# Weights of attention and of the second FFN copied to bf16 in DRAM ahead of their loads, and one variance product moved

**Profiler page.** One profiled execution on the slowest core, in us unless ns is written; L12 is line 12 of the kernel. 1 busy time (PEld: TensorE's weight loads), 2 busy tenths in 40 slices (PEclk: granted clock), 3 DMA queues, 4 the chain that ended last, 5 costly groups with the idle time before them and its releaser, 6 DMA issues.

```text
span 3843.9 us, 68271 instructions; the slowest of 8 cores (3824.0 to 3843.9 us)
## 1 busy us (share of the span) xinstructions
PE 3631.3 (94%) x24363; PEld 1802.7 (47%) x24363; DVE 1726.8 (45%) x2947; ACT 1857.0 (48%) x2373; POOL 64.8 (2%) x107
## 2 busy tenths in 40 slices
PE   4999988999999999778999999999999999999998
PEld 1444433444444444445555555655554444444443
DVE  4877753544434444253453525242145433333433
ACT  2466652332223332456778798999991211122221
POOL 0000000000000000000000000000000000000000
PEclk9999999999999999999999999999989999999998
DMA  9646569312333335745636354546756101111101
GB/s 223 195 128 191 192 141 228 124 57 70 110 99 110 99 70 132 180 115 146 170 82 160 94 144 118 145 103 147 141 142 161 44 12 56 55 55 55 56 6 61
DMA packets 151830, 443.59 MB, mean 115 GB/s; under 512 B 15264, under 2 KB 67680, under 8 KB 135776
## 3 DMA queue, kind: packets, MB, share of 16 engines
q1 hardware_dynamic: 125664, 345.40, 30.7%
q0 software_dynamic: 25840, 93.82, 12.1%
HBM read 363.50 MB, written 127.14 MB: 128 GB/s over the span
## 4 chain that ended last, share of the span: by engine, by line
PE 85%; DMA 6%; DVE 4%; issue 2%; ACT 1%; SPq 1%; DVEq 0%; POOL 0%; ACTq 0%; POOLq 0%
PE pair L758 15%; PE pair L743 15%; PE pair L734 15%; PE pair L1251 10%; PE pair L328 7%; PE pair L1277 5%; PE pair L1340 3%; PE pair L337 3%; PE pair L1331 3%; PE pair L1336 2%; PE pair L1326 2%; PE pair L1256 2%; DMA ADAF<-w_adaT 1%; DMA Win<-conv_in 1%; PE pair L1285 1%
## 5 line engine op out<-in xcount | busy, mean ns | idle before, releaser
L1418 ACT ACTIVATE PT<-pair 128x1024 bf16<-128x1024 f32 (+1 forms) x1088 | 1037.8, 997 | 220.1 <-PE pair L1251 115.1
L806 ACT ACTIVATE SL<-pair 128x512 f32<-128x512 f32 x352 | 207.5, 590 | 1090.4 <-PE pair L734 1082.4
L743 PE MATMUL pair<-Hf,Wu 128*128 128x512 bf16 x2816 | 668.4, 380 | 15.6 <-DMA Wu<-w_up 15.6
L734 PE MATMUL pair<-Hf,Wg 128*128 128x512 bf16 x2816 | 666.2, 379 | 0.0
L758 PE MATMUL pair<-Gt,Wd 128*128 128x512 bf16 x2816 | 614.7, 381 | 12.2 <-DVE Gt L867 7.0
L1251 PE MATMUL pair<-Q,KA 68*128 68x512 bf16 x1792 | 545.9, 386 | 24.8 <-DMA Q<-gqd 15.9
L867 DVE TENSOR_TENSOR Gt<-pair,SL 128x512 bf16<-128x512 f32 x352 | 243.0, 691 | 621.0 <-PE pair L743 525.0
L743 PEld LDWEIGHTS pair<-Hf,Wu 128*128 128x128 bf16 x2816 | 276.1, 98 | 349.9 <-issue 19.5
L758 PEld LDWEIGHTS pair<-Gt,Wd 128*128 128x128 bf16 x2816 | 276.2, 98 | 348.1 <-issue 18.4
L734 PEld LDWEIGHTS pair<-Hf,Wg 128*128 128x128 bf16 x2816 | 276.1, 98 | 333.6 <-issue 2.9
L1277 PEld LDWEIGHTS pair<-VA,PT 128*128 128x128 bf16 x7168 | 337.6, 98 | 189.2 <-issue 24.6
(11 more groups left out here) (173 smaller groups left out, 3021.2 us busy)
## 6 DMA issues: line engine op xcount, KB each, us to landing
ADAF<-w_adaT SPq DMA_DIRECT2D x72, 512.0 KB, 4.8
AXf<-axs SPq DMA_DIRECT2D x64, 512.0 KB, 5.8
ADA<-w_adaT SPq DMA_DIRECT2D x40, 512.0 KB, 12.5
Hf<-hs SPq DMA_DIRECT2D x16, 1024.0 KB, 7.5
axs<-AXf SPq DMA_DIRECT2D x32, 512.0 KB, 5.6
AXf<-axs POOLq DMA_DIRECT2D x16, 1024.0 KB, 13.5
axs<-AXf POOLq DMA_DIRECT2D x16, 1024.0 KB, 5.9
out<-AXf SPq DMA_DIRECT2D x32, 512.0 KB, 3.1
```

The costliest lines, as they stand in the source:

```text
L734: ins = pe.matmul(fbank(l, "g", t, f)[:, :], Wg[:, f, kc * 128:(kc + 1) * 128], h[:, kc, :], start=(kc == 0), stop=(kc == KC - 1))
L743: ins = pe.matmul(fbank(l, "u", t, f)[:, :], Wu[:, f, kc * 128:(kc + 1) * 128], h[:, kc, :], start=(kc == 0), stop=(kc == KC - 1))
L1418: act.activation(out=PT[i % 4][:, 0:w], in_=pair[i % 2][:, 0:w], func=AF.Exp).then_inc(m_exp, 1)
```

**Timings so far.**

| | before |
|---|---|
| time, median of 3 runs | 3851.93 us (3843.33 to 3858.31) |
| the profiled execution: its own time | 3845.02 us |
| its span, slowest core | 3843.9 us |
| spans of the 8 cores | 3824.0 to 3843.9 us |
| PE busy | 3631.3 us, 94% |
| DVE busy | 1726.8 us, 45% |
| ACT busy | 1857.0 us, 48% |
| DMA queue of GpSimd (q0) | 93.82 MB, 12.1% |
| DMA queue of SyncE (q1) | 345.40 MB, 30.7% |
| chain that ended last | PE 85%, DMA 6%, DVE 4% |

**Computes.**

```python
for l in range(DEPTH):                       # DEPTH 2, D 1024, S 4096, 16 heads, D_FF 2816
    sh1, sc1, g1, sh2, sc2, g2 = split(silu(c) @ w_ada[l] + b_ada[l], 6)
    h = x * (1 + sc1) + sh1
    if l < 1:
        y = short_conv_mixer(h, conv_w_in, conv_w, conv_w_out)
    else:
        k, v, log_fcum = shared_kv(x, c, w_ada_kv, b_ada_kv, w_k, w_v, w_f, b_f)
        y = forgetting_attention(h, w_q, k, v, log_fcum, w_o)   # causal, logits + F[t] - F[s]
    x = layer_norm(ALPHA * x + g1 * y, ln1_g[l], ln1_b[l])
    h = x * (1 + sc2) + sh2
    y = (silu(h @ w_gate[l]) * (h @ w_up[l])) @ w_down[l]
    x = layer_norm(ALPHA * x + g2 * y, ln2_g[l], ln2_b[l])
return x
```

**Modification.** Seven DRAM buffers in bf16 are new. After the loads for the first FFN, GpSimd issues 44 transfers from DRAM to DRAM that convert the weights of attention and of the second FFN; they are spread over tiles 1 to 6 of the first FFN, and all are waited for before the loads of attention. The later loads of these weights read the bf16 copies. In tile c = 1 of attention the side products stand in another order: "var" of tile 0 comes behind the second k projection, and the steps on VectorE that follow it are spread up to six units beyond the start of tile 2 where they ended two units ahead of it.

```diff
--- before.py
+++ after.py
@@ -63,6 +63,13 @@
     Qd = nc.dram_tensor("qd", [D, S], BF16).ap()
     Gk = nc.dram_tensor("gkd", [NH, 4, S], BF16).ap()
     Gq = nc.dram_tensor("gqd", [NH, 4, S], BF16).ap()
+    CWK = nc.dram_tensor("cwk", [8, 128, KC * 128], BF16).ap()
+    CWV = nc.dram_tensor("cwv", [2, 128, KC * 512], BF16).ap()
+    CWQ = nc.dram_tensor("cwq", [8, 128, KC * 128], BF16).ap()
+    CWO = nc.dram_tensor("cwo", [8, 128, KC * 128], BF16).ap()
+    CWG = nc.dram_tensor("cwg", [NFC, 128, KC * 128], BF16).ap()
+    CWU = nc.dram_tensor("cwu", [NFC, 128, KC * 128], BF16).ap()
+    CWD = nc.dram_tensor("cwd", [8, 128, NFC * 128], BF16).ap()
     Vd = nc.dram_tensor("vd", [8, 128, S // 128 * 132], BF16).ap()
 
     pair = [nc.alloc_psum_tensor("pair%d" % i, [128, 1024], F32) for i in range(4)]
@@ -1046,6 +1053,7 @@
     m_mn = sem("m_mn")
     m_aout = [sem("m_aout%d" % i) for i in range(2)]
     m_hout = sem("m_hout")
+    pre_out = sem("pre_out")
 
     LAG = 3
     units = []
@@ -1109,9 +1117,12 @@
         if c + 1 < NT:
             if c > 1:
                 out_ += [("f", c + 1, 0)] + [("v", c + 1, n) for n in range(4)]
-            out_ += [("k", c + 1, 0), ("var", c - 1, 0), ("q", c + 1, 0)]
-            out_ += [("v", c + 1, n) for n in range(4, 8)]
-            for n in range(1, JIT):
+            if c == 1:
+                out_ += [("k", 2, 0), ("q", 2, 0)] + [("v", 2, n) for n in range(4, 8)] + [("k", 2, 1), ("var", 0, 0), ("q", 2, 1)]
+            else:
+                out_ += [("k", c + 1, 0), ("var", c - 1, 0), ("q", c + 1, 0)]
+                out_ += [("v", c + 1, n) for n in range(4, 8)]
+            for n in range(2 if c == 1 else 1, JIT):
                 out_ += [("k", c + 1, n), ("q", c + 1, n)]
         else:
             out_ += [("var", c - 1, 0)]
@@ -1670,7 +1681,7 @@
             for x, at_ in enumerate(calm(i + 1, begin["var", c, 0] - 2, 16)):
                 dve_at[at_].append(("cen" if x % 2 == 0 else "sqs", c, x // 2))
         elif kind == "var":
-            end = base[c + 2] - 2 if c + 2 < NT else begin["var", c, 0] + 30
+            end = base[c + 2] + (6 if c == 0 else -2) if c + 2 < NT else begin["var", c, 0] + 30
             for x, at_ in enumerate(calm(i + 1, end, 16)):
                 dve_at[at_].append(("scl" if x % 2 == 0 else "out", c, x // 2))
 
@@ -1895,15 +1906,27 @@
                 pool.wait_ge(m_aout[h], 16 * c)
             pool.dma_start(out=rows(AXf, 4 * h, 4 * h + 4), in_=AXS[1][c][:, 2048 * h:2048 * h + 2048]).then_inc(m_ald[h], 16)
 
+    PRE = [(CWK, w_k, lo, lo + 2) for lo in range(0, 8, 2)] + [(CWV, w_v, lo, lo + 1) for lo in range(2)]
+    PRE += [(CWQ, w_q, lo, lo + 2) for lo in range(0, 8, 2)] + [(CWO, w_o, lo, lo + 2) for lo in range(0, 8, 2)]
+    for lo_ in range(0, NFC, 2):
+        PRE += [(CWG, w_gate[1], lo_, lo_ + 2), (CWU, w_up[1], lo_, lo_ + 2)]
+    PRE += [(CWD, w_down[1], lo, lo + 1) for lo in range(8)]
+
+    def pool_precast():
+        for i, (dst, src_, lo, hi) in enumerate(PRE):
+            pool.wait_ge(f_g, NFC + NFC * (NT - 2) * i // len(PRE) + 1)
+            pool.dma_start(out=dst[lo:hi], in_=src_[lo:hi]).then_inc(pre_out, 16)
+        pool.wait_ge(pre_out, 16 * len(PRE))
+
     def pool_mix():
         pool.wait_ge(f_g, NFC * (NT - 1) + 8)
-        pool.dma_start(out=Wk[:, :, :], in_=w_k.rearrange("n p c -> p n c")).then_inc(mk_in, 16)
+        pool.dma_start(out=Wk[:, :, :], in_=CWK.rearrange("n p c -> p n c")).then_inc(mk_in, 16)
         pool.wait_ge(f_g, NFC * (NT - 1) + 16)
-        pool.dma_start(out=Wv[:, :, :], in_=w_v.rearrange("n p c -> p n c")).then_inc(mv_in, 16)
+        pool.dma_start(out=Wv[:, :, :], in_=CWV.rearrange("n p c -> p n c")).then_inc(mv_in, 16)
         pool.wait_ge(f_g, NFC * NT)
         pool.wait_ge(f_u, NFC * (NT - 1) + 3)
         pool.dma_start(out=Wf[:, :], in_=w_f).then_inc(mf_in, 16)
-        pool.dma_start(out=Wq[:, :, :], in_=w_q.rearrange("n p c -> p n c")).then_inc(mq_in, 16)
+        pool.dma_start(out=Wq[:, :, :], in_=CWQ.rearrange("n p c -> p n c")).then_inc(mq_in, 16)
         pool.wait_ge(f_u, NFC * NT)
         for i in range(2):
             pool.memset(VST[i][:, :, :, :, 64:66], 1.0).then_inc(m_ones, 1)
@@ -1913,7 +1936,7 @@
         for r in range(3):
             pool.dma_start(out=Gq[:, 1 + r, :], in_=flat(OTs[0])[0:NH, :]).then_inc(m_onesout, 16)
         pool.wait_ge(m_exp, base[1] - 2)
-        pool.dma_start(out=Wo[:, :, :], in_=w_o.rearrange("n p c -> p n c")).then_inc(mo_in, 16)
+        pool.dma_start(out=Wo[:, :, :], in_=CWO.rearrange("n p c -> p n c")).then_inc(mo_in, 16)
         pool_ax(0)
         for c in range(NT - 1):
             pool_ln(c)
@@ -1925,10 +1948,11 @@
 
     def pool_wgroup(l, W_, src_, sems, i):
         lo, hi = FG[i]
-        pool.dma_start(out=W_[:, lo:hi, :], in_=src_[l, lo:hi].rearrange("f p c -> p f c")).then_inc(sems[i], 16)
+        src_ = src_[0] if l == 0 else CWG if W_ is Wg else CWU
+        pool.dma_start(out=W_[:, lo:hi, :], in_=src_[lo:hi].rearrange("f p c -> p f c")).then_inc(sems[i], 16)
 
     def pool_wd(l, m):
-        pool.dma_start(out=Wd[:, m, :], in_=w_down[l, m]).then_inc(wd_in[m], 16)
+        pool.dma_start(out=Wd[:, m, :], in_=w_down[0, m] if l == 0 else CWD[m]).then_inc(wd_in[m], 16)
 
     def pool_weights_0():
         pool.wait_ge(ada_s, ADA_H2)
@@ -2054,6 +2078,7 @@
             pool.dma_start(out=Wout[:, 4 * i:4 * i + 4, :],
                            in_=conv_out[4 * i:4 * i + 4].rearrange("n p c -> p n c")).then_inc(wout_in[i], 16)
         pool_weights_0()
+        pool_precast()
         pool_mix()
 
     sp_prog()
```

**After the run.** Run time went up by 1.2%.

The changed kernel took 3895.85 and 3897.68 us, against 3843.33 to 3858.31 us before: ratio 1.0118, 95% interval 1.0071 to 1.0166, so 1.2% slower. Runs in which the four cores of one or both dies had a lower granted clock throughout are left out everywhere, which leaves two times for the changed kernel and only one for some experiments. The experiments are therefore read first by the length of their stages on eight cores.

A forecast was written before the change was run, and what follows sets the result against it. It took TensorE to bound the kernel, with nearly all idle time near the change early in attention. Terms 11 + 2.7 + 3 - 1 gave about 16 us, from 3852 to 3836 us, with 8 times in 10 between 3820 and 3852.

The forecast's parts named there:

- the term of 1 us for the copies: First FFN: about 12.25 Wo-sized transfers, 390 us of one queue over six tiles, fit at DMA share 0.28; charged 1 us.
- The rival that traffic costs by itself: Follow-up experiments: added traffic costs through HBM and the DMA engines wherever it is put, 3885 to 3900 us; no chance given.
- the rival that GpSimd disturbs VectorE: Experiment with copies issued at other times: GpSimd's queue and its descriptors disturb VectorE, about 3890 us; no chance given.
- The wait of 11 us for the sum of squares and 2.7 us of clock go: Early attention: "var" behind six more projections removes the first variance product's 11 us wait and about 2.7 us of clock recovery.
- 3 us from the faster load of Wo: Start of attention tile 1: halving the load's read side, 4 MB to 2 MB, saves 3 us of 10.5 us TensorE idle.
- The way to slower that was named: Attention tile 1: affine steps end later, AXf reaches y products late, some 10 us; slower by over 0.5% had chance 0.07.
- The copies delay tile loads in the first FFN: First FFN: part of the slower case, which gave 3862 us with the old wait only half gone.

**Why the prediction was wrong.**

It forecast 3836 us, 16 us faster; the kernel became slower, 3896 to 3898 us. The step that failed is the term of 1 us for the copies: they cost the first FFN about 68 us.

- **The main cause.** Copying the weights to bf16 in DRAM during the first FFN made that stage some 68 us longer: from its first up product to the first full score product of attention the kernel took 1073.2 us before and 1140.8 us after. With the copies alone it took 1141.6 us, with the moved variance product alone 1075.9 us. At five tile borders the copies lengthened a chain of transfers on SyncE's queue (store the residual tile AXf, wait, load the next, store h, wait, load h) from 24.2-25.6 us to 34.5-41.8 us. Two loads of 512 KB, rows of the weight w_adaT, stand behind this chain. VectorE waited 82.0 us for such rows in place of 10.9; the last piece of the FFN's hidden tile (Gt) stood behind that wait in VectorE's program, and TensorE waited for it 7.3 to 15.2 us at each border, 55.9 us together.
- **That it was the chain and not the traffic**: with the same copies issued in the first third and during the down products of each tile, away from the stores, the stage took 1078.3 us, and with the copies left in place and only the two row loads moved ahead of the stores it took 1070.8 us, although the chain of stores and loads still took 30.5 to 41.1 us. The rival that traffic costs by itself, and the rival that GpSimd disturbs VectorE, are both excluded by these two; VectorE's busy time was also the same before and after (1726.8 and 1726.3 us).
- **Copies fit because 390 us of queue spread over 600 us at a DMA share of 0.28, so they cost 1 us.** This was the wrong step. The share of 0.28 is an average over five tiles: before, it was 0.79 in the 30 us in which a tile is stored (846 to 876 us) and 0.13 in the 84 us behind them, and the evenly spread copies came into the 30 us too. That TensorE was busy for 600 of 600 us said nothing about how near the waits behind it were: VectorE already waited up to 4.3 us for the rows at each of the five borders, and the first 21 down products hide about 5 us (they take 4.7 us, and 5.2 us were absorbed per border in the changed kernel).
- **About a sixth of the loss is the clock.** From 700 to 1400 us the changed kernel ran 3001 products in place of 3245, which is 52.6 us of work at the old pace (244 x 700 / 3245), while its waits there were 44.1 us; the other 8.5 us go with a granted clock of 0.97 in place of 1.00. It stood at 0.50 in the gap before 900 us and at 0.81 in the 10 us behind it, where 38 products ran in place of 48, and then at the upper level again. Over the whole kernel the down products of both FFNs were busy 625.7 us in place of 614.7; these 11.0 us and the 55.9 us of waits make 66.9 us, close to the 67.6 us lost.
- **The wait of 11 us for the sum of squares and 2.7 us of clock go.** The wait went whole, and the moved variance product alone shortened attention tiles 1 to 7 by 17.1 us, more than these 13.7. Not foreseen was that a second wait for a load of Q, 4.0 to 6.8 us on every core before, went with it, and that the waits for a load of HX grew by some 3 us. Why the one went and the other grew was not tested.
- **3 us from the faster load of Wo.** Too much. The load landed in 22.0 us in place of 31.7, yet TensorE idled 10.8 us of the 20 around it, as before (10.5). With the copies alone attention gained 2.2 us, less than the cores of one run differ, and with both parts it was as long (1236.0 us) as with the product alone (1236.2 us). That attention gained 17.3 us where 16.7 were forecast is in part luck: the term for the product was too small and the one for Wo too large.
- **The way to slower that was named**, the late AXf behind the moved affine steps, did not come: TensorE's waits for AXf in attention were 9.4 to 9.6 us before and after. "The copies delay tile loads in the first FFN" pointed at the right stage, but the tile loads had time to spare: at the one border where no row loads stood behind the stores, the chain took 52.8 us and TensorE did not stop. It was the rows of w_adaT behind them that had none, and the copies were given no price of their own there.

What stays open: how much faster the kernel with both repairs would be as a whole. The stages say some 17 us from attention and nothing from the first FFN, but the runs are too few to show it in the time. Open too is why pairs of cores had a granted clock of 0.81 for 100 to 200 us in single runs, which cost them 20 to 40 us.

**What to carry to other kernels.**

Before putting transfers into a stage with a low average DMA share, look at when in a tile the share is high, and at which small loads are queued behind stores that are waited for: one such load, read by an engine in the middle of its program, passes every delay on. The nearness of such a wait is seen on the engine that reads the load (here VectorE's 10.9 us in five pieces, the longest 4.3, against about 5 that were hidden), not on the bottleneck, which shows no idle time until the slack is used up. Put bulk copies into the part of the tile that has no transfers, or issue the small loads ahead of the stores, if their buffers are free by then; either alone brought the stage back here, to 1078.3 and 1070.8 us from 1140.8 (1073.2 before).

**What the runs showed of the hardware that was not expected.**

A converting copy of 512 KB (bf16 side) from DRAM to DRAM landed in 5.0 to 12.9 us, in the median 5.3 to 8.4 by weight. With one such copy issued about every 10 us, a plain 1 MB store on another queue took 12.6 us in place of 7.7. The DMA share was 0.50 over the stage, but 0.92 in the 37 us of one tile border (851 to 888 us). Reading bf16 in place of float32 shortened the landing of 2 MB from 31.7 to 22.0 us (Wo), from 17.3 to 9.1 us (Wk), from 23.0 to 15.2 us (Wv) and from 26.3 to 10.3 us (Wq), each beside other traffic, but on no path that mattered: attention gained at most 2.2 us.
